# Attention's steps in slots between the quarters of the projection and out tiles

## The diff under test

The 24 projection quarters and the out tiles' 8 quarters get numbers from 0. Before quarter `at`, each of the three engines calls `attention(at)`, which runs what tables put in that slot. Norms of q and k keep their order; the bias products go to slot 10; heads 0 to 3 have their scores in slots 11 to 14, heads 4 to 7 in slots 19 to 22; weights follow one slot later and transposes two. Values are computed for pairs of heads in slots 21, 22, 25 and 26, and are normalised from PSUM directly. The out tiles wait for a pair of heads at a time. Scores use one bank for each half where they had two; the transposed weights of all heads are kept in a memory slot that is free by then.

```diff
+SQUARES_AT = {4 * t + 4: t for t in range(4)}
+QK_MEAN_AT = {4 * t + 5: t for t in range(4)}
+QK_SCALE_AT = {4 * t + 6: t for t in range(4)}
+BIAS_AT = 10
+SCORES_AT = {11: 0, 12: 1, 13: 2, 14: 3, 19: 4, 20: 5, 21: 6, 22: 7}
+WEIGHTS_AT = {at + 1: h for at, h in SCORES_AT.items()}
+TURN_AT = {at + 2: h for at, h in SCORES_AT.items()}
+V_AT = {20: 0, 24: 1}
+VALUES_AT = {21: 0, 22: 1, 25: 2, 26: 3}
+O_MEAN_AT = {at + 1: b for at, b in VALUES_AT.items()}
+O_SCALE_AT = {at + 2: b for at, b in VALUES_AT.items()}
+VALUES_BANK = [1, 7, 4, 5]
...
+                if acc == "attn_acc":
+                    act = in2[tile[1]]
+                else:
+                    act, n = row_input(tile)
+                    pe.wait_ge(in_lo, n + 1)
                 for q in range(4):
+                    if acc == "attn_acc":
+                        attention(24 + 4 * tile[1] + q)
+                        if q % 2 == 0:
+                            pe.wait_ge(o_lo, 2 * tile[1] + q // 2 + 1)
...
+            def attention(at):
+                if at == BIAS_AT:
+                    pe.wait_ge(in_hankel, 16)
+                    for i in range(4):
+                        B.claim(pe, ("bias", i))
+                        B.finish(mm(bank[4 + i % 2][:, :], C("anti"), hankel[:, 2 * i:2 * i + 2, :], True, True),
+                                 ("bias", i))
+                if at in QK_MEAN_AT:
+                    for hf in range(2):
+                        i = 2 * QK_MEAN_AT[at] + hf
+                        B.claim(pe, ("qk_ms", i))
+                        pe.wait_ge(qk_sq, i + 1)
+                        B.finish(mm(bank[6 + hf][:, :], C("mean_hd"), sqb[:, hf, :], True, True), ("qk_ms", i))
+                if at in SCORES_AT:
+                    h = SCORES_AT[at]
+                    for i in range(0 if h < 4 else 4, 4 if h < 4 else 8):
+                        B.released(pe, ("qk", i))
+                    for m in range(2):
+                        B.claim(pe, ("s", h, m))
+                        q, k = qT[HD * m:HD * (m + 1), h, :], kT[HD * m:HD * (m + 1), h, :]
+                        mm(bank[4 + m][:, 0:P], q[:, 0:P], k[:, 0:P], True, True)
+                        B.finish(mm(bank[4 + m][:, P:P + T], q[:, P:T], k[:, :], True, True), ("s", h, m))
+                if at in TURN_AT:
+                    h = TURN_AT[at]
+                    B.claim(pe, ("at", h))
+                    pe.wait_ge(attn_ready, h + 1)
+                    for j in range(3):
+                        last = nc.tensor.transpose(bank[6][:, j * P:(j + 1) * P], A[:, h % 2, j * P:(j + 1) * P],
+                                                   C("ident"))
+                    B.finish(last, ("at", h))
+                if at in VALUES_AT:
+                    b = VALUES_AT[at]
+                    B.claim(pe, ("o", b))
+                    for tt in range(TT):
+                        B.released(pe, ("v", 2 * (b // 2) + tt))
+                    for h in (2 * b, 2 * b + 1):
+                        B.released(pe, ("at", h))
+                        o = bank[VALUES_BANK[b]][:, (h % 2) * T:(h % 2 + 1) * T]
+                        mm(o, V[:, 0, h * P:(h + 1) * P], AT[:, h, 0:T], True, False)
+                        last = mm(o[:, P:T], V[:, 1, h * P:(h + 1) * P], AT[:, h, T:T + P], False, True)
+                    B.finish(last, ("o", b))
+                if at in O_MEAN_AT:
+                    b = O_MEAN_AT[at]
+                    B.claim(pe, ("o_ms", b))
+                    pe.wait_ge(o_sq, b + 1)
+                    B.finish(mm(bank[6][:, :], C("mean_v"), hT[:, 2 * b:2 * b + 2, :], True, True), ("o_ms", b))
...
             for t in range(6):
                 tile = DT[t]
                 for q in range(4):
+                    attention(4 * t + q)
...
+                if at in TURN_AT:
+                    h = TURN_AT[at]
+                    B.ready(act, ("at", h))
+                    B.release(nc.scalar.copy(AT[:, h, :], bank[6][:, 0:384]), ("at", h))
+                if at in SCORES_AT:
+                    h = SCORES_AT[at]
+                    act.wait_ge(logit_ready, h + 1)
+                    for m in range(2):
+                        for qb in range(2):
+                            a, n = m * 384 + qb * P, P + qb * P
+                            j = 2 * m + qb
+                            last = fn(L[:, h % 2, a:a + n], L[:, h % 2, a:a + n], ACT.Exp,
+                                      bias=st[:, h % 2, 4 + j:5 + j], accum_out=st[:, h % 2, 8 + j:9 + j])
+                    last.then_inc(p_ready, 1)
+                if at in VALUES_AT:
+                    b = VALUES_AT[at]
+                    B.ready(act, ("o", b))
+                    fn(hT[:, 2 * b:2 * b + 2, :], bank[VALUES_BANK[b]][:, :], ACT.Square).then_inc(o_sq, 1)
+                if at in O_MEAN_AT:
+                    b = O_MEAN_AT[at]
+                    B.ready(act, ("o_ms", b))
+                    B.release(fn(hT[:, 2 * b:2 * b + 2, :], bank[6][:, :], ACT.Ln, bias=C("eps")), ("o_ms", b))
+                    B.released(act, ("o_ms", b))
+                    fn(hT[:, 2 * b:2 * b + 2, :], hT[:, 2 * b:2 * b + 2, :], ACT.Exp, scale=-0.5).then_inc(o_rstd, 1)
+                if at in O_SCALE_AT:
+                    b = O_SCALE_AT[at]
+                    act.wait_ge(o_ready, b + 1)
+                    nc.scalar.copy(in2[b // 2][:, 0, 2 * (b % 2):2 * (b % 2) + 2, :], oT[:, 2 * b:2 * b + 2, :])\
+                        .then_inc(o_hi, 1)
...
+                if at in SCORES_AT:
+                    h = SCORES_AT[at]
+                    if h == 0:
+                        for i in range(4):
+                            B.released(dve, ("bias", i))
+                        dve.wait_ge(lam_ready, 1)
+                    s = st[:, h % 2, :]
+                    if h >= 2:
+                        dve.wait_ge(attn_ready, h - 1)
+                    for m in range(2):
+                        B.ready(dve, ("s", h, m))
                         for qb in range(2):
                             a, n = qb * P, P + qb * P
-                            last = ts_(A[:, h % 2, a:a + n], L[:, h % 2, a:a + n], s[:, 8 + qb:9 + qb], None, ALU.mult)
-                        link(last)
-                        for qb in range(2):
-                            a, n = qb * P, P + qb * P
-                            last = stt(out=A[:, h % 2, a:a + n], in0=L[:, h % 2, 384 + a:384 + a + n],
-                                       scalar=s[:, 12 + qb:13 + qb], in1=A[:, h % 2, a:a + n], op0=ALU.mult,
-                                       op1=ALU.add)
-                        last.then_inc(attn_ready, 1)
-                    if i - 1 in PAIR_AT:
-                        b = PAIR_AT[i - 1]
-                        for h in (2 * b, 2 * b + 1):
-                            B.released(dve, ("o", h))
-                        dve.wait_ge(o_rstd, b + 1)
-                        stt(out=oT[:, 2 * b:2 * b + 2, :], in0=oT[:, 2 * b:2 * b + 2, :], scalar=small[:, 26:27],
-                            in1=hT[:, 2 * b:2 * b + 2, :], op0=ALU.mult, op1=ALU.mult).then_inc(o_ready, 1)
-                    if i in (10, HEADS + 4):
-                        t = int(i > 10)
-                        input_lo(("attn_out", t), oT[:, 4 * t:4 * t + 4, :])
+                            j = 2 * m + qb
+                            last = V_.tensor_tensor_reduce(L[:, h % 2, m * 384 + a:m * 384 + a + n],
+                                                           bank[4 + m][:, a:a + n], bias[:, h, T - n:T], 1.0, -3e38,
+                                                           ALU.add, ALU.max, s[:, j:j + 1])
+                        B.release(last, ("s", h, m))
+                    for m in range(2):
+                        B.released(dve, ("s", h, m))
+                    ts_(s[:, 4:8], s[:, 0:4], -1.0, None, ALU.mult).then_inc(logit_ready, 1)
+                if at in WEIGHTS_AT:
+                    h = WEIGHTS_AT[at]
+                    s = st[:, h % 2, :]
+                    dve.wait_ge(p_ready, h + 1)
+                    if h >= 2:
+                        B.ready(dve, ("at", h - 2))
+                    link(V_.reciprocal(s[:, 8:12], s[:, 8:12]))
+                    link(ts_(s[:, 12:14], s[:, 10:12], small[:, 24:25], None, ALU.mult))
+                    for qb in range(2):
+                        a, n = qb * P, P + qb * P
+                        last = ts_(A[:, h % 2, a:a + n], L[:, h % 2, a:a + n], s[:, 8 + qb:9 + qb], None, ALU.mult)
+                    link(last)
+                    for qb in range(2):
+                        a, n = qb * P, P + qb * P
+                        last = stt(out=A[:, h % 2, a:a + n], in0=L[:, h % 2, 384 + a:384 + a + n],
+                                   scalar=s[:, 12 + qb:13 + qb], in1=A[:, h % 2, a:a + n], op0=ALU.mult,
+                                   op1=ALU.add)
+                    last.then_inc(attn_ready, 1)
+                if at in O_SCALE_AT:
```

(169 more changed lines are left out.)

22 lines of the change are left out of this document (7 added, 15 removed).

## The computation

```python
def diff_attention(h, w_in, q_gain, k_gain, lam_params, subln_w, w_out, rel_bias, lambda_init):
    ...
    q, k, v = jnp.split(h @ w_in, 3, axis=-1)
    q = rms_norm(q.reshape(b, s, ATTN_HEADS, 2, d), q_gain).transpose(3, 0, 2, 1, 4)
    k = rms_norm(k.reshape(b, s, ATTN_HEADS, 2, d), k_gain).transpose(3, 0, 2, 1, 4)
    ...
        def probs(qb, kk):
            logits = jnp.einsum('bhqd,bhkd->bhqk', qb, kk).astype(jnp.float32) * scale + bias
            return jax.nn.softmax(jnp.where(visible, logits, -jnp.inf), axis=-1)

        attn = probs(q1b, k1) - lam * probs(q2b, k2)
        return jnp.einsum('bhqk,bhkv->bhqv', attn.astype(v.dtype), v)
    ...
    o = rms_norm(o, subln_w) * (1.0 - lambda_init)
    o = o.transpose(0, 2, 1, 3).reshape(b, s, ATTN_WIDTH)
    return o @ w_out
```

## Baseline

| what | before |
| --- | --- |
| time, median of 3 runs | 1692.68 us (1690.08 to 1693.85) |
| profiled execution, its own time | 1692.45 us |
| span of its profile | 1690.6 us |
| TensorE matmul, busy share of the span | 95% |
| VectorE, busy share | 76% |
| ScalarE, busy share | 65% |
| mean granted clock of TensorE | 0.977 of full speed |

### Profiler output for the unedited kernel

How to read it: one execution, slowest core, us unless ns; L and a number is a source line. 1 busy time by engine, 2 the same in 40 slices (tenths; PEclk the granted TensorE clock), 3 DMA queues, 4 the chain that set the end, 5 groups by cost and what they waited for, 6 DMA issues and landing times.

```text
span 1690.6 us, 25077 instructions
## 1 busy us (share of the span) xinstructions
PE 1598.4 (95%) x9182; PEld 1278.1 (76%) x9182; DVE 1277.7 (76%) x1522; ACT 1091.6 (65%) x1287; POOL 49.9 (3%) x40
## 2 busy tenths in 40 slices
PE   6988999999899989899999999999999999999997
PEld 6857999999798989677676676676676776776775
DVE  4456545454587784799899898998998998998995
ACT  4555444443464473677777777877877777777774
POOL 0000000000001100000000000000000000000000
PEclk8989999999899999899999999999999999999998
DMA  7422445545253238699999999999999999998980
GB/s 272 157 93 100 146 163 196 189 165 182 71 192 112 97 136 304 250 363 387 340 373 376 346 374 375 344 374 376 336 376 356 348 373 343 372 380 324 380 314 11
DMA packets 187916, 455.11 MB, mean 269 GB/s; under 512 B 4008, under 2 KB 4378, under 8 KB 187850
## 3 DMA queue, kind: packets, MB, share of 16 engines
q1 hardware_dynamic: 184384, 443.56, 71.7%
q0 software_dynamic: 2784, 9.65, 2.2%
q10 hardware_dynamic: 682, 0.99, 0.2%
HBM read 448.93 MB, written 5.26 MB: 269 GB/s over the span
## 4 chain that ended last, share of the span: by engine, by line
issue 55%; PE 36%; DVE 4%; ACT 2%; POOL 2%; DMA 0%; DVEq 0%; POOLq 0%; ACTq 0%
PE bank L613 36%; POOL out L579 1%; POOL mem L587 1%; DMA mem<-x 0%; DVE mem L1425 0%; DVE mem L1354 0%; DVE split_mem L1386 0%; POOL mem L560 0%; ACT mem L1078 0%; DVE mem L1509 0%; ACT split_mem L1038 0%; DVE mem L1578 0%; DVE split_mem L1391 0%; DVE mem L1541 0%; DVE mem L1553 0%
## 5 line engine op out<-in xcount | busy, mean ns | idle before, releaser
L613 PE MATMUL bank<-split_mem 128*128 128x256 f32 (+1 forms) x8064 | 1465.7, 343 | 42.9 <-DVE split_mem L1776 15.6
L613 PEld LDWEIGHTS bank<-split_mem 128*128 128x128 f32 (+1 forms) x8064 | 1148.8, 179 | 332.9 <-issue 26.5
L1764 DVE TENSOR_TENSOR split_mem<-mem,split_mem 128x1024 fp32r<-128x1024 f32 x672 | 816.3, 1223 | 104.8 <-ACT split_mem L1297 93.2
L1297 ACT CAST split_mem<-mem 128x1024 fp32r<-128x1024 f32 x672 | 706.6, 1052 | 226.0 <-PE bank L613 225.1
L1386 DVE TENSOR_TENSOR split_mem<-mem,split_mem 128x1024 fp32r<-128x1024 f32 x172 | 210.5, 1229 | 196.8 <-ACT split_mem L1038 196.7
L1038 ACT CAST split_mem<-mem 128x1024 fp32r<-128x1024 f32 x172 | 179.7, 1047 | 222.1 <-PE bank L613 222.0
L613 PE MATMUL bank<-mem 128*64 128x128 f32 (+7 forms) x376 | 50.5, 335 | 9.1 <-DVE mem L1354 5.6
L613 PEld LDWEIGHTS bank<-mem 128*64 128x64 f32 (+2 forms) x376 | 41.4, 195 | 14.4 <-issue 12.4
L613 PE MATMUL bank<-mem,cst 128*128 128x256 f32 (+2 forms) x134 | 38.1, 428 | 9.5 <-ACT mem L1017 4.6
L1771 DVE TENSOR_TENSOR mem<-mem,bank 96x512 f32<-96x512 f32 x56 | 37.8, 676 | 0.0
L613 PEld LDWEIGHTS bank<-mem,cst 128*128 128x128 f32 x134 | 24.0, 190 | 16.4 <-issue 14.1
(11 more groups left out here) (168 smaller groups left out, 441.1 us busy)
## 6 DMA issues: line engine op xcount, KB each, us to landing
mem<-moe_w_gate SPq DMA_DIRECT2D x56, 2048.0 KB, 9.3
mem<-moe_w_up SPq DMA_DIRECT2D x56, 2048.0 KB, 9.6
mem<-moe_w_down SPq DMA_DIRECT2D x56, 2048.0 KB, 9.6
mem<-ssd_w_in SPq DMA_DIRECT2D x10, 2048.0 KB, 8.0
mem<-ffn_w_gate SPq DMA_DIRECT2D x7, 2048.0 KB, 7.9
mem<-ffn_w_up SPq DMA_DIRECT2D x7, 2048.0 KB, 7.9
mem<-ffn_w_down SPq DMA_DIRECT2D x7, 2048.0 KB, 8.1
mem<-attn_w_in SPq DMA_DIRECT2D x6, 2048.0 KB, 8.6
```

Of the source, the lines that this page charges most:

```text
L613: return nc.tensor.matmul(o, lhsT, rhs, start=start, stop=stop, skip_group_check=shared)
L1297: nc.scalar.copy(wsplit[:, EXPERT_BUFFER[n % EXPERT_SPLITS], 0, :].rearrange("p (k n) -> p k n", n=w.shape[2]), quarter(w, q)).then_inc(w_ ...
L1764: tt_(lo, quarter(w, q), hi.bitcast(F32), ALU.subtract).then_inc(w_lo, 1)
```

## Forecast, written ahead of the run

TensorE was taken to set the time where the change acts: 41.3 us of attention alone less 23 us of work left 18 us, less 7 us of returning waits gave 11 us gained, so 1682 us, range 1674 to 1690.

## Timing with the edit

Change in run time: -0.53%.

The changed kernel takes 1684.26 us, the median of 8 runs (1679.34 to 1687.80); the kernel before takes 1692.47 us in as many. The ratio is 0.9947 with a 95% interval of 0.9928 to 0.9966: 8.2 us, or half a per cent, faster.

A forecast was written before the change was run, and what follows sets the result against it.

The forecast's parts named there:

- What there was to gain: From first bias product to first out tile: 41.3 us less about 23 us of TensorE's work, at most 18 us.
- 23 us of TensorE's own work: TensorE's attention work moved between the quarters: 19.5 us for eight heads at full clock plus 3.6 us of bias products.
- terms for one head: On TensorE: scores 0.93 us, transposes about 0.4, values 0.65, half of a 1.02 us mean; given as 2.4 us.
- What comes back as waits: In a score slot, VectorE and ScalarE hand over in turn for 5.8 us against TensorE's 4.3 us: 1.5 us wait.
- The term that was mis-sized: New TensorE waits take back 7 us of 18: 12 us over eight slots, about half hidden, plus about 1 us.
- 1 us for the last norms: At the out tiles, which wait behind the last pairs' norms: about 1 us added.
- The step that failed: In the score slots, quarters split in advance hide about half of 12 us, starting each group of four heads ahead.
- The way to be slower: Splitting no longer runs ahead: eight slots of 5.8 + 3.0 us, 36 us of waits, about 1711 us; slower chance 0.05.

## Review

### Why the prediction was right, and where it went wrong

The changed kernel takes 1684.26 us where the kernel before takes 1692.47 us, a ratio of 0.9947 (0.9928 to 0.9966). The kernel before ran attention's heads in one piece, after all quarters of the projection tiles; the changed one runs a head's steps in slots, each ahead of one quarter of a weight tile. The main cause of the gain is that TensorE now fills the time in which it waited for VectorE and ScalarE with these quarters. With the rewritten steps kept but all heads run again ahead of the first out tile, the kernel took 1692.69 us, a ratio of 1.0005 (0.9996 to 1.0015), and the waits of up to 3.1 us and the half clock (0.52 from 116 to 120 us) were back.

**What there was to gain.** The prediction subtracted 23 us of TensorE's own work from the 41.3 us that the heads had taken in one piece, and got 18 us of idle time and half clock. (Its terms for one head add up to 2.5 us, not 2.4, which takes 0.4 us off without changing the 18.) This held, to about a microsecond. The stretch from the first mean of q to the last product of the out tiles took 126.8 us before. With ScalarE's cast moved ahead of its attention steps it took 110.3 us and had 2.7 us of waits, so without them about 107.6 us: 19.2 us less than before.

**What comes back as waits.** The prediction said that ScalarE and VectorE would hand over to each other in each slot (VectorE's logits, ScalarE's exponentials, then ScalarE's cast of a weight quarter to its high part and VectorE's subtraction for the low part, the remainder) and need 5.8 us for it where TensorE needs 4.3 us. This mechanism was right: the logits of successive heads came 5.48 us apart, and up to 6.87 us where the scaling of q fell into the same slot. With two needless copies on ScalarE in the loop the period became 5.99 us, the stretch grew by 4.0 us (2.4 us of waits and 1.5 us of one more quarter at half clock), and the kernel took 1688.71 us. With the cast taken out of the loop the waits fell from 8.9 to 2.7 us and the kernel took 1674.95 us.

**The term that was mis-sized.** The prediction let 7 us come back: 12 us of waits over eight slots, half of it hidden behind quarters split in advance, and 1 us for the last norms. TensorE's waits measured 8.9 us, and a fall of the clock, for which the sum had no term, cost 1.6 us more: from the mean at 124.75 us to the transposes at 130.08 us it took 5.3 us, and 3.7 us in the kernel with the cast ahead, at full clock. So 19.2 - 8.9 - 1.6 = 8.7 us should be left. The stretch gained 7.9 us and the medians differ by 8.2 us, where 11 us were forecast; about 0.8 us is not assigned to any wait. That 1682 us came so near to 1684.26 us is in part luck: the gain on offer was put 1 us too low and what comes back 3.5 us too low, and the two partly cancel.

**The step that failed.** The prediction took the waits to be for split quarters, about half of which the quarters split in advance would hide. In the changed kernel no quarter in these slots waited. The lead held, and TensorE waited instead for attention's own steps, which split quarters cannot hide: 5.1 us for attention weights and 3.8 us for ScalarE to read bank 6 of PSUM, which transposes and means share. Neither place was the cause. With the transposes one slot later the waits for weights vanished, but waits for ScalarE's copies of the transposes came up and the stretch shrank by only 1.4 us. With two of the means in another bank TensorE waited 8.8 us, as long as before that move, and the stretch took 1.4 us longer, with one more quarter at half clock. The loop of the two engines sets the pace, and TensorE waits wherever it next depends on it.

The Trainium skill, in "Trainium Architecture — The Big Picture", section "Inside one NeuronCore", says that each engine has its own instruction stream and that the engines run in parallel and synchronize only through semaphores. The trace agrees: VectorE waited 23.5 us for casts and ScalarE 19.7 us for logits while both had other work further on in their streams.

**Slower.** The way to be slower, slots of 8.8 us in which nothing is split ahead, did not come about: casts kept ahead of TensorE, and the longest wait in a slot was 3.14 us.

### What to carry to other kernels

Interleaving a chain of dependent steps with independent matmuls fills TensorE's gaps, but each in-order engine that feeds both must be looked at as well: add up the loop of hand-overs, not the busy shares. Here VectorE and ScalarE were busy for less than two thirds of the time among the heads (24 to 25 of each 40 us), and their loop of 5.5 us still set the pace. Put work that stands outside such a loop (here the cast of the next quarter, which needs only its weights and a free buffer) ahead of work that waits for the other engine in it: that one move was worth as much as the whole change, 1684.26 to 1674.95 us.

### What the runs showed of the hardware

The granted clock of TensorE fell to its half level behind waits that are short by themselves: after 1.33 and 1.42 us with only three transposes (0.55 us) between them, the granted clock was 0.65 from 124 to 128 us, and the next quarter took 4.81 us where the one ahead of the waits had taken 3.33 us. And the same wait had different ends. Behind a wait of 3.14 us for the attention weights, the next quarter took 3.12 us after the change and 4.61 us in the kernel with the means in another bank, which does the same up to there. The Trainium skill, in "TensorE: Matmul & The Clock Gate", section "Part 1: The HAM clock gate", says that the gate's phase is not tied to the kernel, so the number of slow matmuls differs from run to run. The traces agree, with 3.12 against 4.61 us. The start shows it too: from 26 to 28 us the granted clock was 0.50 in the profile before and 0.95 in the one after, with the same instructions up to there.
